# Attention's projections split into quarters between the score steps, rotation straight from PSUM, and the last accumulations of layer 0 alternated with the next norm's products

## The diff under test

A unit is now k, v or one q group of one tile. The units of tiles 0 and 1 are computed ahead of the scores; those of tiles 2, 3 and 4 are cut into quarters that PE takes between score steps, while the tile ahead of them is attended to. Rotation reads the product in PSUM on VectorE (shuffle and two products with the gain folded in); GpSimd keeps the sum of the two and, for later units, squares the shuffled product. The late units share two PSUM banks, in which the root is also written. The q buffer holds two tiles; P of a block comes up to five steps behind its exponential, with six buffers in place of four, and one pair of banks for the outputs in place of two. The weights of q, the rotation table and the output weights are loaded in parts. In layer 0's tail the accumulations of a tile alternate with the norm products of the tile before it, and layer 1's first projections of tiles 0 and 1 are placed ahead of the norm products of the last two tiles. The diff, cut to its core:

```diff
     wa = RW.take("wa", [128, 8, 512], BF16)
-    qTa = RX.take("qTa", [128, 4, NT], BF16)
+    qTa = RX.take("qTa", [128, 4, 1024], BF16)
     kTa = RX.take("kTa", [128, NT], BF16)
     va = RX.take("va", [128, NB, 2, 128], BF16)
-    tab_off = RX.cur
     tab = RX.take("tab", [128, 2, SEQ], F32)
-    PTa = [RX.place(f"PTa{i}", [128, 1024], BF16, tab_off + i * 2048) for i in range(4)]
-    den = [RX.place(f"den{i}", [128, 512], F32, tab_off + 8192 + i * 2048) for i in range(2)]
-    aq = [RX.take(f"aq{i}", [128, 512], F32) for i in range(3)]
+    PTa = [RX.take(f"PTa{i}", [128, 1024], BF16) for i in range(NPT)]
+    den = [RX.take(f"den{i}", [128, 512], F32) for i in range(2)]
...
@@ -892,8 +892,22 @@
         return keys
 
     def a_units(l):
-
-        return [(ti, 0) for ti in range(5)] + [(ti, f) for ti in out_tiles(l) for f in range(1, 5)]
+        out = []
+        for pair in ((0, 1), (2,), (3,), (4,)):
+            for ti in pair:
+                out += [("k", ti, 0), ("v", ti, 0)]
+            for ti in pair:
+                out += [("q", ti, f) for f in range(4) if ti in out_tiles(l)]
+        return out
+
+    def a_ramp(l):
+        return sum(ti < 2 for _, ti, _ in a_units(l))
...
+
+        out = []
+        for ti in (2, 3, 4):
+            a = a_first(l, ti - 1) if ti > 2 else 0
+            b = a_first(l, ti)
+            us = [u for u, t in enumerate(a_units(l)) if t[1] == ti]
+            for j, u in enumerate(us):
+                for part in range(4):
+                    out.append((a + (4 * j + part) * (b - a - 4) // (4 * len(us)), u, part))
+        return out
+
+    def a_last_part(l):
+        return {u: s for s, u, part in a_parts(l) if part == 3}
...
+
+        out, end = [], -9
+        for qi in range(len(out_blocks(l))):
+            ns = [n for n, t in enumerate(a_tiles(l)) if t[0] == qi]
+            first = max(ns[0] + 2, end + 3)
+            out += [max(first + i // 2, n + 1) for i, n in enumerate(ns)]
+            end = out[-1]
+        assert all(out[n] <= n + NPT - 1 for n in range(len(out)))
+        return out
+
+    def a_steps(l):
+        return max(a_P_steps(l)) + 3
+
+    def a_pq(l, u):
+        r = a_ramp(l)
+        return ps[u % 4] if u < r else ps[6 + (u - r) % 2]
+
+    def a_root(l, u):
+        r = a_ramp(l)
+        return ps[4 + a_normed(l).index(u) % 2] if u < r else ps[6 + (u - r) % 2]
...
+        kind, ti, f = a_units(l)[u]
         s0, n, _ = TILES[ti]
...
-            mm = pe.matmul(ps[u % 4][:, 0:n], lhsT=wbc[:, k, 0:128] if f == 0 else wa[:, k, (f - 1) * 128:f * 128], rhs=hT[:, k, s0:s0 + n], start=k == 0, stop=k == 7)
-        mm.then_inc(*sig("a_pq", l, u))
...
+                    pe.wait_ge(*at("a_t1", l, u - 4))
+            elif u >= r + 2:
+                pe.wait_ge(*at("a_v" if a_units(l)[u - 2][0] == "v" else "a_fin", l, u - 2))
+        bank = a_pq(l, u)
+        if kind == "v":
+            nb = n // 128
+            for b in range(part * nb // of, (part + 1) * nb // of):
+                for k in range(8):
+                    mm = pe.matmul(bank[:, b * 128:(b + 1) * 128], lhsT=hT[:, k, s0 + b * 128:s0 + (b + 1) * 128], rhs=wbc[:, k, 128:256], start=k == 0, stop=k == 7)
+        else:
+            for k in range(part * 8 // of, (part + 1) * 8 // of):
+                mm = pe.matmul(bank[:, 0:n], lhsT=wbc[:, k, 0:128] if kind == "k" else wa[:, k, f * 128:(f + 1) * 128], rhs=hT[:, k, s0:s0 + n], start=k == 0, stop=k == 7)
+        if part == of - 1:
+            mm.then_inc(*sig("a_pq", l, u))
 
     def pe_a_ss(pe, l, u):
-        n = TILES[a_units(l)[u][0]][1]
-        pe.wait_ge(*at("a_sq", l, u))
-        if u >= 2:
-            pe.wait_ge(*at("a_ln", l, u - 2))
...
+            pe.wait_ge(*at("a_v", l, a_unit(l, "v", tile_of(kb))))
         for g in range(2):
-            mm = pe.matmul(pp[2 + qi % 2][:, g * 512:(g + 1) * 512], lhsT=va[:, kb, g, :], rhs=PTa[n % 4][:, g * 512:(g + 1) * 512], start=ki == 0, stop=end)
+            if ki == 0 and qi >= 1:
+                pe.wait_ge(*at("a_y", l, qi - 1, g))
+            mm = pe.matmul(pp[2][:, g * 512:(g + 1) * 512], lhsT=va[:, kb, g, :], rhs=PTa[n % NPT][:, g * 512:(g + 1) * 512], start=ki == 0, stop=end)
         mm.then_inc(*sig("a_P", l, n))
 
     def pe_att(pe, l):
         pe.wait_ge(*at("i_bones", 2))
         pe.wait_ge(*at("ld_wak", l))
+        pe.wait_ge(*at("ld_mnegb"))
...
-        pe_a_ss(pe, l, len(units) - 1)
-        pe.wait_ge(*at("a_fin", l, len(units) - 1))
-        pe.wait_ge(*at("a_v", l, 4))
-        pe.wait_ge(*at("ld_mnegb"))
+        pe_a_ss(pe, l, a_ramp(l) - 1)
         nn = len(a_tiles(l))
-        pe_a_S(pe, l, 0)
-        for n in range(nn):
-            if n + 1 < nn:
-                pe_a_S(pe, l, n + 1)
-            pe_a_P(pe, l, n)
+        last = a_last_part(l)
+        steps = a_P_steps(l)
+        for s in range(-1, a_steps(l)):
+            if s + 1 < nn:
+                pe_a_S(pe, l, s + 1)
+            for u in last:
+                if last[u] + 2 == s and units[u][0] != "v":
+                    pe_a_ss(pe, l, u)
+            for n in range(nn):
+                if steps[n] == s:
+                    pe_a_P(pe, l, n)
+            for s_, u, part in a_parts(l):
+                if s_ == s:
+                    pe_a_part(pe, l, u, part, 4)
 
...
             pe_n_sum(pe, l + 1, 1, nt - 1, ps[7])
+            for ti in range(2):
+                pe_m_units(pe, l + 1, ti)
         else:
             for i in range(24, 32):
...
+        kind, ti, f = a_units(l)[u]
+        s0, n, _ = TILES[ti]
+        w = a_normed(l).index(u) % 2
+        bank = a_pq(l, u)
+        g = 2 if kind == "k" else 1
+        if kind == "k":
+            dve.wait_ge(*at(f"ld_tab{ti}", l))
+        if a_normed(l).index(u) >= 2:
+            dve.wait_ge(*at("a_fin", l, a_normed(l)[a_normed(l).index(u) - 2]))
+        dve.stream_shuffle(ash[w][:, 0:n], bank[:, 0:n], SWAP)._wait_ge(*at("a_pq", l, u)).then_inc(*sig("a_sh", l, u))
+        dve.scalar_tensor_tensor(out=at1[w][:, 0:n], in0=bank[:, 0:n], scalar=attg[:, g:g + 1], in1=tab[:, 0, s0 - CTX:s0 - CTX + n],
+                                 op0=ALU.mult, op1=ALU.mult).then_inc(*sig("a_t1", l, u))
+        dve.scalar_tensor_tensor(out=at2[w][:, 0:n], in0=ash[w][:, 0:n], scalar=attgs[:, g:g + 1], in1=tab[:, 1, s0 - CTX:s0 - CTX + n],
+                                 op0=ALU.mult, op1=ALU.mult)._wait_ge(*at("a_sh", l, u)).then_inc(*sig("a_t2", l, u))
...
+        if kind == "q" and ti - 2 in out_tiles(l):
+            dve.wait_ge(*at("a_S", l, a_first(l, ti - 1) - 1))
         if ti > 0:
             dve.wait_ge(*at("a_t", l, u))
...
+                if done >= 1 and l + 1 < DEPTH:
+                    dve_n_t(dve, l + 1, 1, done - 1, c)
         if l + 1 < DEPTH:
-            dve_m_units(dve, l + 1, 0)
-            dve_n_tile(dve, l + 1, 1, nt - 1)
+            for ti in range(2):
+                dve_m_units(dve, l + 1, ti)
+                dve_n_tile(dve, l + 1, 1, nt - 2 + ti)
         else:
             for i in range(24, 32, 2):
...
+        n = TILES[a_units(l)[u][1]][1]
+        w = a_normed(l).index(u)
+        if w >= 2:
+            act.wait_ge(*at("a_ss", l, a_normed(l)[w - 2]))
+        if a_units(l)[u][1] == 0:
+            act.activation(out=asq[w % 2][:, 0:n], in_=a_pq(l, u)[:, 0:n], func=AF.Square)._wait_ge(*at("a_pq", l, u)).then_inc(*sig("a_sq", l, u))
+        else:
+            act.activation(out=asq[w % 2][:, 0:n], in_=ash[w % 2][:, 0:n], func=AF.Square)._wait_ge(*at("a_sh", l, u)).then_inc(*sig("a_sq", l, u))
+
...
+        w = a_normed(l).index(u)
+        if w >= 2:
+            act.wait_ge(*at("a_rs", l, a_normed(l)[w - 2]))
...
+                act.activation(out=PTa[s % NPT][:], in_=pp[s % 2][:], func=AF.Exp)._wait_ge(*at("a_S", l, s)).then_inc(*sig("a_ex", l, s))
+            for qi in range(len(out_blocks(l))):
+                if steps[a_end(l, qi)] + 1 == s:
+                    act_a_dr(act, l, qi)
+            for u in last:
+                if last[u] + 2 == s and units[u][0] != "v":
+                    act_a_rs(act, l, u)
 
     def act_y_cp(act, i):
...
             if l + 1 < DEPTH:
+                if done >= 1:
+                    act_n_h(act, l + 1, 1, done - 1)
                 if done >= 0:
                     act_n_rs(act, l + 1, 1, done, ps[7])
-                    act_n_h(act, l + 1, 1, done)
                 if done >= -1:
                     act_n_sq(act, l + 1, 1, done + 1)
             elif done >= 0:
                 for c in range(1, 8, 2):
                     act_y_cp(act, 8 * done + c)
         if l + 1 < DEPTH:
+            act_m_units(act, l + 1, 0)
+            act_n_h(act, l + 1, 1, nt - 2)
             act_n_rs(act, l + 1, 1, nt - 1, ps[7])
+            act_m_units(act, l + 1, 1)
             act_n_h(act, l + 1, 1, nt - 1)
         else:
...
+        rest = [(hf, part) for hf in range(2) for part in range(1, 5)]
+        for u in a_normed(l):
```

(154 more changed lines are left out.)

107 lines of the change are left out of this document (54 added, 53 removed).

## The program it belongs to

```python
def window_attention(pl, pc, qn_g, kn_g, sink, rows, cols, need_ctx_out):
    ...
    ql = axial_rope(rms_norm(pl['att_q'].reshape(bsz, n, ATT_Q_HEADS, dh), qn_g), rows, cols)
    kl = axial_rope(rms_norm(pl['att_k'].reshape(bsz, n, ATT_KV_HEADS, dh), kn_g), rows, cols)
    vl = pl['att_v'].reshape(bsz, n, ATT_KV_HEADS, dh)
    kc = rms_norm(pc['att_k'].reshape(bsz, lc, ATT_KV_HEADS, dh), kn_g)
    ...
    prob = jax.nn.softmax(jnp.concatenate([s_sink, s_ctx, s_band], axis=-1), axis=-1).astype(vl.dtype)
    o = (jnp.einsum('bngrqk,bkgd->bnqgrd', prob[..., 1:1 + lc], vc)
         + jnp.einsum('bngrqk,bnkgd->bnqgrd', prob[..., 1 + lc:], vb))
...
    for layer in range(DEPTH):
        ...
        ul = modulate(rms_norm(x, norm1_g[layer]), mod_l[0], mod_l[1]) @ w_in[layer]
        ...
        x = x + mod_l[2] * (y_l @ w_out[layer])
        x = x + mod_l[5] * sq_relu_mlp(modulate(rms_norm(x, norm2_g[layer]), mod_l[3], mod_l[4]),
                                       w_up[layer], w_down[layer])
```

## Baseline

| | before |
|---|---|
| median of 3 runs (lowest to highest) | 2805.82 us (2792.78 to 2934.91) |
| profiled execution: its time, its span | 2798.01 us, 2796.5 us |
| PE, DVE, ACT, POOL busy in it | 84%, 58%, 45%, 23% |
| exponential of a score step (ACT, 160 of them) | 1018 ns each |
| denominator and output products (DVE, in layer 0's scores) | 694 and 683 ns each |
| Ln and Exp of a unit's root (ACT, layer 1) | 599 and 630 ns each |

### Profiler output for the unedited kernel

One profiled execution on the slowest core, in us unless ns is written; L12 is line 12 of the kernel. 1 busy time (PEld: TensorE's weight loads), 2 busy tenths in 40 slices (PEclk: granted clock), 3 DMA queues, 4 the chain that ended last, 5 costly groups with the idle time before them and its releaser, 6 DMA issues.

```text
span 2796.5 us, 42321 instructions; the slowest of 8 cores (2781.6 to 2796.5 us)
## 1 busy us (share of the span) xinstructions
PE 2345.5 (84%) x14602; PEld 1208.5 (43%) x14602; DVE 1620.1 (58%) x2818; ACT 1261.9 (45%) x2306; POOL 641.4 (23%) x640
## 2 busy tenths in 40 slices
PE   3687878877678999999995977687776799999998
PEld 3334655444124455554442446554431244444444
DVE  1444876666634566666664448766574346666665
ACT  3655764665783511111135547646657733111112
POOL 1023442666400000000000323426582000000000
PEclk7899989988899999999997999898898999999999
DMA  9541940003305434541411203200032051221203
GB/s 189 181 65 16 92 40 1 9 1 46 46 1 151 76 61 76 76 61 31 62 61 70 42 1 24 16 1 9 1 46 46 29 137 31 31 45 31 46 16 121
DMA packets 167099, 145.76 MB, mean 52 GB/s; under 512 B 59052, under 2 KB 145196, under 8 KB 166640
## 3 DMA queue, kind: packets, MB, share of 16 engines
q0 software_dynamic: 140976, 83.56, 23.2%
q1 hardware_dynamic: 25920, 59.49, 6.2%
HBM read 200.37 MB, written 26.21 MB: 81 GB/s over the span
## 4 chain that ended last, share of the span: by engine, by line
PE 61%; ACT 11%; DVE 11%; issue 8%; POOL 5%; DMA 2%; DVEq 0%; POOLq 0%; ACTq 0%; SPq 0%
PE ps L1020 16%; PE ps L1007 16%; PE ps L989 6%; PE ps L736 5%; PE ps L485 3%; ACT X_PTa L1844 2%; PE ps L958 2%; POOL X_at L1951 2%; DMA Y_wm<-w_mod 2%; DVE W_ntmp L1136 1%; ACT H_hT L1591 1%; DVE Ym_mPT L1292 1%; PE ps L420 1%; DVE X_mh L1306 1%; PE ps L630 1%
## 5 line engine op out<-in xcount | busy, mean ns | idle before, releaser
L1020 PE MATMUL ps<-Y_hid,Y_yT 128*128 128x512 bf16 (+1 forms) x2304 | 491.3, 369 | 23.1 <-DVE X_xT L1528 23.1
L1871 ACT ACTIVATE Y_rl<-ps 128x512 f32<-128x512 f32 (+1 forms) x288 | 164.3, 573 | 713.4 <-PE ps L1007 701.1
L1007 PE MATMUL ps<-H_hT,Y_yT 128*128 128x512 bf16 (+1 forms) x2304 | 481.7, 367 | 2.3 <-DVE X_xT L1487 2.3
L1528 DVE SCALAR_TENSOR_TENSOR X_xT<-ps,C_modp,X_xT 128x512 f32<-128x512 f32 (+1 forms) x576 | 405.0, 720 | 65.3 <-PE ps L1020 28.7
L1510 DVE TENSOR_TENSOR Y_hid<-Y_rl 128x512 bf16<-128x512 f32 (+1 forms) x288 | 189.8, 663 | 316.2 <-ACT Y_rl L1871 315.6
L1020 PEld LDWEIGHTS ps<-Y_hid,Y_yT 128*128 128x128 bf16 x2304 | 223.9, 98 | 266.2 <-issue 31.2
L1007 PEld LDWEIGHTS ps<-H_hT,Y_yT 128*128 128x128 bf16 x2304 | 225.4, 98 | 247.0 <-issue 3.2
L989 PE MATMUL ps<-Y_yT,W_wo 128*128 128x512 bf16 (+1 forms) x864 | 182.3, 374 | 9.7 <-DVEq L396 9.7
L1844 ACT ACTIVATE X_PTa<-ps 128x1024 bf16<-128x1024 f32 x160 | 156.6, 1018 | 44.9 <-PE ps L949 25.7
L485 PE MATMUL ps<-H_hT,W_mw 128*128 128x512 bf16 (+1 forms) x640 | 137.0, 377 | 37.4 <-DVE W_graw L1175 30.7
L2106 POOL DMA_DIRECT2D Y_yT<-w_up x16 | 14.2, 889 | 634.8 <-PE ps L989 329.0
(11 more groups left out here) (278 smaller groups left out, 4243.5 us busy)
## 6 DMA issues: line engine op xcount, KB each, us to landing
xs_scratch<-X_xT SPq DMA_DIRECT2D x8, 2048.0 KB, 7.5
X_xT<-xs_scratch SPq DMA_DIRECT2D x8, 2048.0 KB, 20.2
Y_yT<-w_up POOLq DMA_DIRECT2D x16, 1024.0 KB, 8.4
Y_yT<-w_down POOLq DMA_DIRECT2D x32, 512.0 KB, 7.0
W_wm<-w_mod POOLq DMA_DIRECT2D x12, 1024.0 KB, 8.5
Y_xin<-x SPq DMA_DIRECT2D x16, 512.0 KB, 9.5
W_mw<-w_in POOLq DMA_DIRECT2D x8, 1024.0 KB, 15.7
out<-W_xo SPq DMA_DIRECT2D x16, 512.0 KB, 2.7
```

Of the source, the lines that this page charges most:

```text
L1007: mm = pe.matmul(ps[fc][:, 0:n], lhsT=wu[sl % 2][:, k, fc * 128:(fc + 1) * 128], rhs=hT[:, k, s0:s0 + n], start=k == 0, stop=k == 7)
L1020: mm = pe.matmul(ps[4 + i % 3][:, 0:n], lhsT=wd[sl % 2][:, 4 * (c // 4) + fc, (c % 4) * 128:(c % 4 + 1) * 128], rhs=hid[s % 2][:, fc, 0:n] ...
L1528: dve.scalar_tensor_tensor(out=xT[:, c, s0:s0 + n], in0=ps[4 + i % 3][:, 0:n], scalar=modp[l][:, 40 + c, j:j + 1], in1=xT[:, c, s0:s0 + n] ...
L1871: act.activation(out=rl[fc % 2][:, 0:n], in_=ps[fc][:, 0:n], func=AF.Relu)._wait_ge(*at("f_up", l, s, fc)).then_inc(*sig("f_rl", l, s, fc))
```

## A guess before measuring

A different engine holds each stage: POOL and VectorE passes the projections, ScalarE the scores. Attention saves about 64 us, the stretch between layers 10, about 70 in sum: 2735 us, range 2685 to 2795.

## Measured

Change in run time: +0.47%.

| | before | changed |
|---|---|---|
| median of 20 runs each | 2808.82 us | 2820.72 us |
| lowest of them | 2792.78 us | 2803.77 us |
| profiled execution: its time, its span | 2798.01, 2796.5 us | 2813.82, 2812.1 us |
| PE, DVE, ACT, POOL busy | 84, 58, 45, 23% | 85, 57, 44, 21% |

The ratio is 1.0047, with a 95% interval of 1.0026 to 1.0069: the change costs half a per cent. The medians are over all twenty runs of each kernel; the ratio leaves out those taken at a lower clock.

A forecast was written before the change was run, and what follows sets the result against it.

The forecast's parts named there:

- Projections ahead of the scores: Attention, both layers: only the first two tiles' units run ahead, so scores start about 54 and 65 us earlier.
- The ramp: Units of the first two tiles still computed ahead of the scores: some 30 us in layer 0, 26 in layer 1.
- Layer 1's 91 us: Time of attention's projections in layer 1 before the change, POOL busy 73 us of it and PE 62.
- The pace of the score steps: Attention's scores: ScalarE at 83% busy, 38 us a tile against 26; 20 us given back in layer 0, 35 in layer 1.
- Layer 1's number: Layer 1's scores: 35 us given back to late work, at 10 to 12 us for each of three tiles.
- 26 us for twenty steps: Layer 1's scores: time of twenty score steps before the change, against 38 us predicted with late work.
- smaller sum for layer 0: Layer 0's scores: 20 us given back, less than layer 1's 35, as its steps were taken to be slower already.
- The other side: Scores: late units' chain through two PSUM banks and four in-order queues, 2.4 us a step, 2815 us; slower had chance 0.05.
- Between the layers: Layer 0's tail into layer 1: alternating accumulations and norm products, and two tiles' early products, recover 10 us of PE's idle time.

The follow-up runs named there:

- second part of the change alone: The kernel before with only the two tails' hunks: layer 0's accumulations alternating with norm products, two tiles' layer 1 products ahead of the last norms; ratio 0.997.

## Looking back

### Why the prediction was wrong

The prediction was 2735 us, within 2685 to 2795, faster by over 2% the likeliest. The change costs 0.5%. It saves time where it was meant to, and the score stretches (first exponential to the output projection) give it all back: 95 us saved ahead of the scores and 9 between the layers, 113 lost in the scores. The main cause is the order of the ops in the queues of the score steps. In layer 0, moving the P of all later blocks one step earlier won back 34 of the 74 us lost there, and in the kernel before, moving the roots of the denominators two exponentials earlier lost 26 us there by itself.

**Projections ahead of the scores: right in kind, too large in size.** The prediction had the scores start 54 and 65 us earlier. On core 5 they start 46 and 49 us earlier: the stretch from attention's start to the first exponential fell from 80.8 to 34.5 us and from 76.8 to 28.2. The ramp was priced near (30 and 26 us). Layer 1's 91 us before was too long, since that window, 2034 to 2125 us of the slowest core, ran 12 us past the first exponential there. That is 24 us of the miss.

**The pace of the score steps: the step that failed.** The prediction let the steps run at ScalarE's busy time over 83%, the share of the kernel before, and gave 20 us back in layer 0 and 35 in layer 1. Measured, the stretches grew from 121.1 to 195.5 us and from 115.7 to 154.3: 74 and 39 us, so 58 us of the miss stand here, 54 of them in layer 0. ScalarE's work grew by the 19 us that the prediction counted; its busy share fell to 61 and 73%. A busy share isn't a property of an engine; it came from an order of queues, and the change altered that order.

**Layer 1's number came near by luck.** Of its 39 us, 23 were there with no late work between the steps at all, which the prediction put at nothing. And its 26 us for twenty steps before came from the late window: four blocks of 6.97 us, or 115.7 us over 78 steps, make 28 to 30, so by its own rule 25 to 31 us would have come back, not 35. The smaller sum for layer 0, "whose steps are slower now", rests on a window that ran 15 us into the output projection: both layers took 1.48 us a step.

**First half of the loss: denominators' roots too early in ScalarE's queue.** With no late projection work between the steps at all, the changed kernel's stretches took 151 and 139 us, 30 and 23 more than before. The change puts the roots of a block behind the first exponential after the block's last P, where VectorE's denominators are not ready; the kernel before had them behind the third. That shift made alone in the kernel before, one condition in ScalarE's program, took its stretches to 146.8 and 137.6 us, +26 and +22, and the whole kernel 1.65% longer. In one block of layer 1 ScalarE then stood 1.14 us for the denominators and PE 1.78 us for the next exponential, and the granted clock in layer 0's scores (740 to 820 us) fell from 1.00 to 0.89, a mean over a stretch of its two levels, 2.4 and 1.2 GHz. The Trainium skill, page "TensorE: Matmul & The Clock Gate", section "Part 1: The HAM clock gate", says that recent activity of PE releases its clock; the trace agrees in so far as the lower share came with more standing. That the same shift makes up most of the 30 and 23 us in the changed kernel is argued from the like size and from ScalarE's like waits (in 80 us of layer 0 8.6 us for denominators without late work, 10.4 in the kernel before with early roots); the early roots were not taken out there alone.

**Second half: in layer 0 the late units' chain met the blocks' ends one step off.** Products alone added 6 us there, the shuffle, squares, roots and final products another 38.5; in layer 1 the same work added 7 and 8.5. The difference is the two short context blocks: by their gaps of three steps the first P of every later block ran four steps behind its exponential, in layer 1 three. With the gap behind the first context block two steps in place of three, so that every later P came a step earlier, layer 0's stretch fell from 195.5 to 161.2 us. Less lag is not better as such: with two steps at every gap the stretches took 182.3 and 171.0 us, and PE stood 23 and 22 us for the single pair of output banks. What the wrong step looks like, in the changed kernel's layer 0 where the next tile's scores begin, VectorE, ScalarE, then PE:

```profile
770.30 1.42 DVE L1570 TENSOR_TENSOR X_den<-ps,X_esink 64x512 f32<-64x512 f32 x2
773.08 1.40 DVE L1575 TENSOR_TENSOR Y_yT<-ps,X_den 64x512 bf16<-64x512 f32 x2 [1.36 <-ACT X_den L1965]
774.51 0.69 DVE L1549 TENSOR_TENSOR X_qTa<-X_at,ps 128x512 bf16<-128x512 f32 x1
...
771.75 0.63 ACT L1964 ACTIVATE X_den<-X_den 128x512 f32<-128x512 f32 x1 [2.00 <-DVE X_den L1570]
772.95 0.58 ACT L1960 ACTIVATE X_ars<-ps 128x512 f32<-128x512 f32 x1
...
775.45 0.61 PE L1021 MATMUL ps<-X_qTa,X_kTa 64*128 64x512 bf16 x2 [4.24 <-DVE X_qTa L1549]
```

The last q group's root stands behind the roots of the denominators, its final product behind the outputs, and PE can't begin the next tile for 4.24 us. The four products behind that wait take 1.89 us, at a granted clock of 0.50 from 775 to 779 us, and four of the same kind 1.04 us where the clock is full.

**The other side was named, with the wrong mechanism in front.** The prediction's strongest way to a slow end was the chain of late units through two banks at 2.4 us a step, 2815 us; the profiled time was 2813.82 us. Layer 0 did reach 2.4 us a step (195.5 us over 82 steps), layer 1 2.0. But that chain is the cause of about 47 us (38.5 and 8.5), the products of 13, and 53 came with neither, so that the sum met the time so closely is partly luck. A time within 2% of the kernel before had a chance of 0.30, yet the range ended below 2815.

**Between the layers: right.** The prediction had 10 us. The second part of the change alone measured 0.997 (0.9957 to 0.9983), about 8 us: the tail 17 us shorter, layer 1's first products 8 us longer. That these are longer because two tiles' products now run where the last norms compete with their evictions on VectorE is argued, not shown.

**What stays open.** An edit that moved layer 1's roots of denominators a step later did not help there: the stretch grew from 154.3 to 172.5 us, although ScalarE's wait for denominators was gone. It also put P three to a step and its first four steps behind, so it doesn't judge the roots. The early roots are shown as a cause in the kernel before, where nothing else stands between the steps; how to place them among late units was not found. The one output pair was not tried by itself; in the changed kernel PE waited for it 3.6 us in each layer.

### What to carry to other kernels

Before work is interleaved into a pipeline of in-order queues, write down for each step what every engine does and which result of the same step it stands for; two ops placed two exponentials too early (two roots of 0.63 us, behind denominators of 1.42 us) cost 22 to 26 us over 16 to 18 blocks. Price such a stretch by that order and not by busy time over the old share. Look at short blocks at the start: here the offset of one step that they left lasted to the end of the layer and was worth 34 us. And read a pace between marks in the trace, not between round numbers: here windows that were 12 and 15 us off made two layers of equal pace look different.

### What the runs showed of the hardware

The final product on VectorE took a median of 1754 ns before for q groups (678 at least) and 688 ns after, at most 691, with the same shape:

```profile
L1440 DVE TENSOR_TENSOR X_qTa<-X_at,X_ars x32: 678/1754/1759, 672.1 to 2100.3; 128x512 bf16<-128x512 f32 x32
```

```profile
L1549 DVE TENSOR_TENSOR X_qTa<-X_at,ps x32: 686/688/691, 668.0 to 2185.2; 128x512 bf16<-128x512 f32 x32
```

The change writes the root to PSUM, so one of its two inputs left SBUF, and GpSimd's passes beside it became fewer. The Trainium skill, page "SBUF — State Buffer", section "SBUF: two separate sides", says that a VectorE op with two SBUF inputs and a GpSimd op that reads SBUF take the same pair of ports, one after the other. The trace agrees: in the changed kernel the rotation's product whose tensor inputs both lie in SBUF, L1536, varies from 740 to 1127 ns, and the one of the same shape that reads PSUM and SBUF, L1534, from 730 to 752. Which of the two changes, the place of the root or the fewer passes, gave the 1.07 us was not tried apart, nor what it is worth in the kernel's time.
